# One V row in four added by the vector engine, and three of four groups of a choice of experts made in the eighth round

**Trace summary.** One profiled execution on the slowest core, in us unless ns is written; L12 is line 12 of the kernel. 1 busy time (PEld: TensorE's weight loads), 2 busy tenths in 40 slices (PEclk: granted clock), 3 DMA queues, 4 the chain that ended last, 5 costly groups with the idle time before them and its releaser, 6 DMA issues.

```text
span 2280.8 us, 16914 instructions
## 1 busy us (share of the span) xinstructions
PE 1841.1 (81%) x5186; PEld 914.5 (40%) x5186; DVE 1199.1 (53%) x3112; ACT 429.8 (19%) x1050; POOL 1128.5 (49%) x1028
## 2 busy tenths in 40 slices
PE   3997999997479889867887988778789877676777
PEld 1475885454234334322443433234444432222222
DVE  6654421243884554794345478644555884444441
ACT  1021000122021322212122222122222212111111
POOL 0000000000676465667557667764775777777674
PEclk9968999987699999989999999999999988999999
DMA  9842664364899989989999999999999999999996
GB/s 345 314 143 73 213 224 146 113 224 166 285 347 391 385 301 365 398 307 330 354 390 356 391 405 384 358 355 373 360 357 402 345 330 363 359 367 378 357 373 251
DMA packets 255014, 722.94 MB, mean 317 GB/s; under 512 B 24558, under 2 KB 49742, under 8 KB 254286
## 3 DMA queue, kind: packets, MB, share of 16 engines
q0 software_dynamic: 147456, 536.94, 62.5%
q1 hardware_dynamic: 107470, 184.93, 22.9%
HBM read 720.74 MB, written 1.05 MB: 316 GB/s over the span
## 4 chain that ended last, share of the span: by engine, by line
PE 54%; DMA 14%; issue 9%; DVE 9%; POOL 8%; ACT 4%; another core or an unknown queue 1%; SPq 1%; DVEq 0%; ACTq 0%
PE PS L549 17%; PE PS L729 11%; PE PS L730 10%; DMA gring<-in_peer_v_dram,sel_idx 10%; POOL gring L1527 8%; PE PS L661 7%; DMA gring<-in_peer_u_dram,sel_idx 3%; PE PS L492 3%; PE PS L634 2%; DVE gring L1386 2%; PE PS L598 2%; ACT diags L961 1%; PE PS L615 1%; PE PS L716 1%
## 5 line engine op out<-in xcount | busy, mean ns | idle before, releaser
L1527 POOL DMA_INDIRECT gring<-in_peer_u_dram,sel_idx x512 | 566.4, 1106 | 786.3 <-DVE sel_g L1379 574.4
L729 PE MATMUL PS<-gring,diags 128*128 128x512 f32 x1024 | 565.2, 634 | 323.1 <-ACT diags L961 127.0
L1386 DVE CUSTOM_DVE_ANT_0 gring<-gring,hs 128x1024 f32<-128x1024 f32 x512 | 617.0, 1222 | 385.1 <-DMA gring<-in_peer_u_dram,sel_idx 369.4
L1527 POOL DMA_INDIRECT gring<-in_peer_v_dram,sel_idx x512 | 561.9, 1097 | 342.5 <-PE PS L730 210.5
L730 PE MATMUL PS<-gring,diags 128*128 128x512 f32 x1024 | 544.1, 614 | 0.0
L549 PE MATMUL PS<-wring,hTs 128*128 128x512 f32 (+3 forms) x968 | 416.3, 579 | 11.0 <-DMA wring<-in_hyb_w_in_dram 4.3
L729 PEld LDWEIGHTS PS<-gring,diags 128*128 128x128 f32 x1024 | 177.8, 195 | 616.4 <-issue 420.9
L730 PEld LDWEIGHTS PS<-gring,diags 128*128 128x128 f32 x1024 | 201.1, 196 | 256.9 <-issue 256.9
L961 ACT ACTIVATE diags<-consts,acts 128x128 f32<-128x128 f32 x512 | 184.1, 395 | 487.6 <-PE PS L730 357.8
L549 PEld LDWEIGHTS PS<-wring,hTs 128*128 128x128 f32 x968 | 182.0, 197 | 224.7 <-issue 223.6
L661 PE MATMUL PS<-hTs,wring 128*128 128x256 f32 (+1 forms) x768 | 154.9, 365 | 1.9 <-DVE hTs L989 1.9
(11 more groups left out here) (177 smaller groups left out, 1099.1 us busy)
## 6 DMA issues: line engine op xcount, KB each, us to landing
wring<-in_peer_w_q_dram SPq DMA_DIRECT2D x32, 1024.0 KB
wring<-in_w_ada_dram SPq DMA_DIRECT2D x24, 1024.0 KB
wring<-in_w_up_dram SPq DMA_DIRECT2D x44, 512.0 KB
wring<-in_hyb_w_in_dram SPq DMA_DIRECT2D x20, 1024.0 KB
wring<-in_w_in_dram SPq DMA_DIRECT2D x10, 1024.0 KB
wring<-in_w_down_dram SPq DMA_DIRECT2D x10, 1024.0 KB
wring<-in_hyb_w_out_dram SPq DMA_DIRECT2D x8, 1024.0 KB
gring<-in_peer_u_dram,sel_idx POOLq DMA_INDIRECT x512
```

Of the source, the lines that this page charges most:

```text
L729: pe.e.matmul(ybank[0], d, row[i % NG][:, 0:512], start=first, stop=last)
L1386: e.tensor_tensor_reduce(row[i % NG], row[i % NG], h[t], 1.0, 0.0, ALU.mult, ALU.add, acts[:, c:c + 1]).then_inc(dotted, 1)
L1527: gp.e.indirect_dma_start(out=row[i % NG], out_offset=None, in_=table, in_offset=bass.IndirectOffsetOnAxis(ap=sel_idx[:, c:c + 1], axis=0) ...
```

**Starting point.**

- Time, median of 3 runs: 2284.46 us (2283.06 to 2284.97)
- Profiled execution: its time, its span: 2282.74 us, 2280.8 us
- Mean granted TensorE clock: 0.938
- PE busy: 1841.1 us (81%)
- DVE busy: 1199.1 us (53%)
- ACT busy: 429.8 us (19%)
- POOL busy: 1128.5 us (49%)
- Software-driven DMA queue (the gathers): 536.94 MB, 62.5% of 16 engines' span
- Hardware-driven DMA queue (weights and the rest): 184.93 MB, 22.9%

**Task.**

```python
q = (xc @ w_q).reshape(t, 8, 2, 128)                    # 8 heads
sc = jnp.einsum('thpc,hpnc->thpn', q, sub_keys)         # 128 keys in each half
v_half, i_half = lax.top_k(sc, 16)
cand = (v_half[:, :, 0, :, None] + v_half[:, :, 1, None, :]).reshape(t, 8, -1)
cand_idx = (i_half[:, :, 0, :, None] * 128 + i_half[:, :, 1, None, :]).reshape(t, 8, -1)
top_s, pos = lax.top_k(cand, 16)
expert = jnp.take_along_axis(cand_idx, pos, axis=-1)    # 16 experts per token and head
g = jax.nn.softmax(top_s, axis=-1)
act = gelu(jnp.einsum('thkd,td->thk', u_tab[expert], xc))
y = jnp.einsum('thk,thkd->td', g * act, v_tab[expert])  # x = x + y
```

**Patch.** V rows whose number in the round is 3, 7, 11 or 15 are no longer given to TensorE and the scalar engine: the vector engine multiplies such a row by its weights and adds it to x, in one operation of 1024 columns, and a semaphore of its own, `row_added`, frees the buffer. The list of steps is made anew: of the choice of experts for the next tile, only the work up to the end of the first group has to be done by the end of the seventh round, and the other three groups are spread over the eighth. The totals are now summed from the steps' weights, and the constants PACE are gone.

```diff
--- before.py
+++ after.py
@@ -19,7 +19,6 @@
 NG = 10
 NW = 6
 NB = 6
-PACE = (296.0, 216.3, 243.3)
 
 C_ID, C_MASK, C_FREQ, C_SGN, C_IOTA, C_END = 0, 128, 2176, 2288, 2400, 2416
 
@@ -37,6 +36,11 @@
 }
 
 SPOTS = {0: (0, 512), 512: (1536, 64), 640: (512, 512), 1152: (1664, 64), 1224: (1024, 512), 1736: (1792, 512)}
+def by_vector(j):
+
+    return j % 4 == 3
+
+
 ROUNDS = [(l, tile, hd) for l in range(2) for tile in range(2) for hd in range(8)]
 
 
@@ -207,12 +211,28 @@
             steps.extend(experts[at[0]])
             at[0] += 1
 
-    def together(until, total, *slow):
-        first, spent = at[0], 0.0
-        for gen in slow:
+    def pieces(*gens):
+
+        n, found = len(steps), []
+        for gen in gens:
             for units in gen:
-                spent += units or 1.0
-                upto(min(until, first + int((until - first) * spent / total)))
+                found.append((steps[n:], units or 1.0))
+                del steps[n:]
+            found.append((steps[n:], 0.0))
+            del steps[n:]
+        return found
+
+    def chosen_first(dense, t, l):
+
+        n = next(n for n, (part, _) in enumerate(dense) if ("pick", t, l, 0, 6) in part)
+        return dense[:n + 1], dense[n + 1:]
+
+    def together(until, dense):
+        first, spent, total = at[0], 0.0, sum(units for _, units in dense)
+        for part, units in dense:
+            steps.extend(part)
+            spent += units
+            upto(min(until, first + int((until - first) * spent / total)))
         upto(until)
 
     hy = hybrid(0)
@@ -222,15 +242,14 @@
     put("add", "g1")
     for _ in hy:
         pass
-    c00 = choose(0, 0)
-    while ("pick", 0, 0, 0, 6) not in steps:
-        next(c00)
-    together(16 + 32 * 7, PACE[0], c00, hybrid(1), choose(1, 0))
-    upto(16 + 32 * 8)
-    together(16 + 32 * 15, PACE[1], mla(0), choose(0, 1))
-    upto(16 + 32 * 16)
-    together(16 + 32 * 23, PACE[2], mla(1), choose(1, 1))
-    upto(16 + 32 * 24)
+    now, later = chosen_first(pieces(choose(0, 0)), 0, 0)
+    for part, _ in now:
+        steps.extend(part)
+    for r, gens, t, l in ((7, (hybrid(1), choose(1, 0)), 1, 0), (15, (mla(0), choose(0, 1)), 0, 1),
+                          (23, (mla(1), choose(1, 1)), 1, 1)):
+        now, rest = chosen_first(pieces(*gens), t, l)
+        together(16 + 32 * r, (later + now) if r == 7 else now)
+        together(16 + 32 * (r + 1), rest)
     put("norm", "fin0")
     upto(10 ** 6)
     put("norm", "fin1")
@@ -291,8 +310,8 @@
         vec, ada_read, ms_done, h_ready, x_ready, roped, top_ready, angle, gains_free, ones_ready = (
             sem(n) for n in ("vec", "ada_read", "ms_done", "h_ready", "x_ready", "roped", "top_ready", "angle",
                              "gains_free", "ones_ready"))
-        gate_in, chosen, dotted, weighted, y_added = (
-            sem(n) for n in ("gate_in", "chosen", "dotted", "weighted", "y_added"))
+        gate_in, chosen, dotted, weighted, y_added, row_added = (
+            sem(n) for n in ("gate_in", "chosen", "dotted", "weighted", "y_added", "row_added"))
 
         sq_done, rt_done, exp_done, silu_exp, sin_done, ffn_act, gate_exp, act_done, diag_ready = (
             sem(n) for n in ("sq_done", "rt_done", "exp_done", "silu_exp", "sin_done", "ffn_act", "gate_exp",
@@ -372,7 +391,8 @@
         gather_n = {s: n - 1 for s, n in counted(("u", "v")).items()}
         gathers = [s for s in steps if s[0] in "uv"]
         dot_n = {s[1:]: n for s, n in counted(("u",)).items()}
-        sum_n = {s[1:]: n for s, n in counted(("v",)).items()}
+        sum_n = {s[1:]: n for n, s in enumerate((s for s in steps if s[0] == "v" and not by_vector(s[4])), 1)}
+        add_n = {s[1:]: n for n, s in enumerate((s for s in steps if s[0] == "v" and by_vector(s[4])), 1)}
         round_n = {r: n for n, r in enumerate(ROUNDS, 1)}
         last_of = [("v", l, t, 7, 15) for l, t in ((0, 0), (0, 1), (1, 0), (1, 1))]
         y_n = {(s[1], s[2]): n for n, s in enumerate(last_of, 1)}
@@ -718,6 +738,8 @@
                 ins.then_inc(full[b], 1)
 
             def expert(l, t, hd, j):
+                if by_vector(j):
+                    return
                 n = sum_n[(l, t, hd, j)]
                 i = gather_n[("v", l, t, hd, j)]
                 if (hd, j) == (0, 0) and y_n[(l, t)] > 1:
@@ -725,7 +747,7 @@
                 pe.wait_ge(diag_ready, n)
                 pe.wait_ge(row_landed[i % NG], 16 * (i // NG + 1))
                 d = diags[:, 128 * (n % 4):128 * (n % 4) + 128]
-                first, last = (hd, j) == (0, 0), (hd, j) == (7, 15)
+                first, last = (hd, j) == (0, 0), (hd, j) == (7, 14)
                 pe.e.matmul(ybank[0], d, row[i % NG][:, 0:512], start=first, stop=last)
                 pe.e.matmul(ybank[1], d, row[i % NG][:, 512:1024], start=first, stop=last).then_inc(summed, 1)
 
@@ -1394,8 +1418,19 @@
                                 ALU.mult).then_inc(weighted, 1)
 
             def expert(l, t, hd, j):
+                if not by_vector(j):
+                    return
+                n, i = add_n[(l, t, hd, j)], gather_n[("v", l, t, hd, j)]
+                c = 128 * t + 16 * hd + j
+                ve.wait_ge(weighted, round_n[(l, t, hd)])
+                ve.wait_ge(row_landed[i % NG], 16 * (i // NG + 1))
+                if n > 1:
+                    ve.wait_ge(row_added, n - 1)
+                e.scalar_tensor_tensor(x[t], row[i % NG], acts[:, c:c + 1], x[t], ALU.mult,
+                                       ALU.add).then_inc(row_added, 1)
                 if (hd, j) == (7, 15):
-                    ve.wait_ge(summed, sum_n[(l, t, hd, j)])
+                    ve.wait_ge(row_added, n)
+                    ve.wait_ge(summed, sum_n[(l, t, 7, 14)])
                     for n in range(2):
                         xn = x[t][:, 512 * n:512 * n + 512]
                         ins = e.tensor_tensor(xn, ybank[n], xn, ALU.add)
@@ -1521,6 +1556,8 @@
                     before = gathers[i - NG]
                     if before[0] == "u":
                         gp.wait_ge(dotted, dot_n[before[1:]])
+                    elif by_vector(before[4]):
+                        gp.wait_ge(row_added, add_n[before[1:]])
                     else:
                         gp.wait_ge(summed, sum_n[before[1:]])
                 gp.wait_ge(chosen, chosen_n[(t, l, hd // 2)])
```

**Outcome.** The edit cost 1.7% of the run time.

The changed kernel takes 2318.6 us (median of 10 runs, 2314.85 to 2332.73), the kernel before 2283.76 us beside it. The ratio is 1.0168, with a 95% interval of 1.0142 to 1.0194: slower by 1.7%, where 2250 us (2205 to 2295) had been forecast.

A forecast was written before the change was run, and what follows sets the result against it. The prediction held the kernel bound mostly by its DMA engines from the first gather on: 2284 us, less 51 for TensorE's relief, plus 17 for one dip, gives 2250 us, range 2205 to 2295.

The forecast's parts named there:

- the relief of TensorE: Before the purely sparse end, 206 of 277 us taken off TensorE; a quarter counted as gain, 51 us.
- 17 us for the order: Dense work over eight rounds, three of four groups in one: one more dip charged, 17 us.
- 25 us for a round's dots and adds: Vector engine, each round: 16 dots of 1.222 us and four adds hold it 25 us.
- The dip from which the 17 us were taken: Kernel before, around 1000 us: 222 GB/s, DMA share 0.62, vector engine busy 30.4 of 40 us.
- the 164 us that were forecast: Vector engine: 128 added multiply-adds of 1024 columns at 1.284 us, in sum 164 us.
- The strongest way to be slower: Eighth round, three places: vector engine limits, relief worth nothing, three 17 us dips, 2335 us; slower in all 0.19.

**Why the prediction was wrong.**

**The main cause.** Three of four groups of a choice of experts were put into one round, and there the vector engine, not the transfers, sets the pace. In the three eighth rounds it is busy 72.5 to 73.0 us where it was busy 23, and these rounds take 244 us in sum instead of 148. The first seven rounds of the three tiles got back only 48 of these 96 us. Three kernels show that the order is the cause: the new order alone, with all V rows on TensorE, is slower by 1.0% (0.65 to 1.32%), and the changed kernel with one group or two instead of three in the eighth round is faster than the kernel before (ratios 0.9922 and 0.9943; by the medians 0.7% for both).

The order costs time in two ways. Within the round the vector engine is full: in the last 35 us of the first one it is busy 31.5 us while the DMA share is 0.68. At its start the gather engine, POOL, waits for the choice of the next tile's first group, which the list completes only at the end of the seventh round: 8.7, 10.0 and 6.9 us. In the 20 us around these waits the DMA share falls to 0.82, 0.69 and 0.71, together some 16 us of transfer time by estimate, where the kernel with two groups stands at 0.96 to 1.04. That the vector engine's own work sets the length is shown by the order alone, which has four V rows fewer on it and rounds of 75 instead of 82 us with the same kind of wait at their start. How the 48 us are shared between the two was not measured by a run of its own.

**Two terms of the sum failed.** It took 51 us off for the relief of TensorE; with the V rows alone moved, the kernel gained 4 us by the medians and 7 by the ratio. It charged 17 us for the order; the order alone costs 23 (1.0% of 2292), and with the V rows moved as well, the eighth rounds and the seven before them take 48 us more than in the kernel before. Between 2250 and the measured 2318.6 us lie 69; the relief is the larger part of that, some 45, the order alone adds 6, and the rest came only with both halves together. With 5 us for the relief, the same sum would have said 2296 us, slower than before.

**The price of the eighth round.** The prediction saw the danger, three groups with the dots and the adds on one in-order engine, but charged for it one dip of 17 us in all, though there are three such rounds. It summed 25 us for a round's dots and adds and never added the picks themselves. From the runs a group costs the vector engine about 15 us (68 us with three groups and all V rows on TensorE, 23 without any, so 45 by three). Three groups, 45 us, on top of the 28 us that the same round has with the V rows but without picks, make 73 us, which was measured. The round had taken 48 to 51 us before the change, at DMA shares of 0.86 to 0.96, so the vector engine had to become the limit. The price was to be had beforehand: in the trace of the kernel before, the rows of the picks add up to 271 us for 16 groups, 17 us each (the operations overlap a little, so the busy time is less). The dip from which the 17 us were taken was of the same kind, one burst of picks: from 1005 to 1023 us the vector engine made no dot, and POOL waited 14.0 us for one. The work in the round explains its length: it takes 49 us with no group or one, 61 with two, 82 with three, while the vector engine is busy 28, 39, 57 and 73 us. The late choice, the other part, was in no term of the prediction.

This view of the changed kernel, groups of the vector engine in one eighth round (count, busy us, mean ns, idle before), shows what a group is made of and that little idle time is left (the fifth multiply-add is one that the round before had begun):

```profile
L1410 DVE CUSTOM_DVE_ANT_0 gring<-gring,hs 128x1024 f32<-128x1024 f32 x16 | 19.4, 1215 | 5.1 <-DMA gring<-in_peer_u_dram,sel_idx 5.0
L1429 DVE SCALAR_TENSOR_TENSOR xs<-gring,acts,xs 128x1024 f32<-128x1024 f32 x5 | 6.4, 1279 | 0.0
L1389 DVE TENSOR_TENSOR work<-work 128x512 f32<-128x512 f32 x6 | 4.2, 692 | 0.2
L1387 DVE TENSOR_TENSOR work<-work,consts 128x512 f32<-128x512 f32 x6 | 4.1, 691 | 0.2
L1391 DVE TENSOR_REDUCE work<-work 128x32 f32<-128x512 f32 x6 | 4.1, 686 | 0.2
L1342 DVE FIND_INDEX8 work<-work,PS 128x8 uint32<-128x128 f32 x12 | 3.3, 290 | 0.0
```

The operations of a group are many and short, and each of them could have been priced. The Trainium skill gives for an fp32 tensor_tensor add of N columns (N + 151)/0.96 ns ("VectorE: DVE Perf Modes", "The TRN2 errata — SBUF-src ops pay a fixed extra latency per instruction"), 691 ns at 512 columns; the comparison and the multiplication in the rows above agree with it, at 691 and 692 ns.

**The relief of TensorE: the larger miss.** The prediction counted 277 us off TensorE and a quarter of what lies before the last tile, 51 us, off the time. It also counted 31 rounds with V rows where there are 32, and the one left out, the last, is the place where the relief shows. The V rows alone, with the old order, gave 0.3% (ratio 0.9969, 0.9946 to 0.9992; medians 2288.13 and 2292.42 us), and the profile has it at the end, not in the dense rounds: from the moment when the activations of the last round are weighted to the end, with only its 16 V rows to add, 42.2 us became 33.0, while the first seven rounds of the first tile took 416.9 us instead of 409.4, at a DMA share of 0.94 and 0.96. By these shares the transfers held these rounds nearly all the time, not three quarters of it; TensorE's idle time in front of V rows grew from 323.1 to 451.2 us. Nor was the relief 277 us: the matmuls of V rows fell by 156. A V row's first matmul takes 728 ns on average instead of 634, and the granted clock fell to 0.876 from 0.938. It fell where TensorE had less to do: in the three eighth rounds TensorE was busy 27 to 31 us instead of 31 to 33, and the granted clock there was 0.75 to 0.82 of the upper of its two levels, 2.4 GHz, instead of 0.89 to 0.99 (the lower is 1.2 GHz). The Trainium skill says that the gate follows how busy the engine has recently been ("TensorE: Matmul & The Clock Gate", "What's actually happening"), and this trace agrees. What the lower clock costs in time was not isolated: the kernel is 0.3% faster in spite of it, but of its ten runs the one with the lowest clock (0.872) was the slowest, 2296.32 us, and the one with the highest (0.883) the fastest, 2278.76 us.

**The V rows on the vector engine: priced right, and plainly harmful only where it is full.** 128 multiply-adds of 1.283 us are the 164 us that were forecast. In the last tile, where the engine has room, no cost shows: with both halves of the change in, its seven rounds took 311.4 us instead of 312.5. In the full eighth rounds they do cost time: with the order alone these take 224.4 us in sum, with the V rows as well 243.9, 6.5 us for each round's four adds of 5.1. This is part of why the two halves together lose more (1.7%) than the sum of them alone (1.0 less 0.3%); what makes up the rest was not taken apart, and the whole change and its halves stand beside different runs of the kernel before, at 2283.76 and at 2292.42 us.

**The strongest way to be slower** was named rightly, in the vector engine, the eighth round, all three places. Its three dips make 51 us, and the eighth rounds with the seven before each did lose 48; as the 17 us came from the size of a dip and not from the work in the round, that this is so close is partly luck. With the picks' own 45 us a round in the sum, slower would have been the likeliest case, and it had a chance of 19%.

**What to carry to other kernels.**

When work is moved into another stretch, add up the busy time of every engine in that stretch, the moved work's own rows included, before counting on what is relieved elsewhere. An engine that is half idle over the whole span can be the limit in one round, and if the operations that free the buffers stand in its queue, the transfers stop with it. When a result is moved to the last moment, ask who runs ahead and needs it earlier: here the gathers run ten rows ahead of the sums. Work taken off an engine that waits for transfers turned into more waiting here; the gain was at the end, where the transfers run out.

**What had not been expected of the hardware.**

The vector engine's multiply-add of 1024 columns with a weight per partition takes 1.283 us, 61 ns more than its dot of the same size (1.222 us), though it reads the same number of elements and writes as many. But each dot is followed by a read of the accumulator of 82 ns (41.8 us for 512 of them, a row of its own in the trace), so a U row costs the engine 1.304 us, more than a V row. Over the first seven rounds of a tile, gathers and weights together moved 351 to 377 GB/s in all six kernels, at DMA shares of 0.94 to 0.99, whether TensorE had 512 V rows or 384.
